# Split weights 128 bytes further on: stationary tiles at multiples of 256 bytes

## The edit

`shift_of` gives the distance, in elements of four bytes, by which a split chunk's tiles lie behind the start of their half. It was 12 in the value stages and 0 elsewhere; it is 32 elsewhere now. So 128 bytes past a multiple of 256 becomes a multiple of 256, for `w_hi` and `w_lo`, in all stages but FV and GV. What is written, read and waited for stays the same, in the same order.

```diff
         def shift_of(c):
 
-            return 12 if any(C0[s] <= c < C0[s] + 4 for s in ("FV", "GV")) else 0
+            return 12 if any(C0[s] <= c < C0[s] + 4 for s in ("FV", "GV")) else 32
 
         def split_half(t, c, j):
```

## The program it belongs to

```python
def first_block(x, ...):
    for layer in range(DEPTH):                      # DEPTH = 2
        h = rms_norm(x, norm_mix_g[layer])
        if layer < N_A_LAYERS:
            x = x + fox_mixer(h, ...)               # h @ w_in, attention, ctx @ w_out
        else:
            x = x + mla_mixer(h, ...)
        x = x + sq_relu_mlp(rms_norm(x, norm_ffn_g[layer]), ffn_w_up[layer], ffn_w_down[layer])
...
    return rms_norm(x, final_norm_g)

def sq_relu_mlp(h, w_up, w_down):                   # w_up 1024 x 4096, w_down 4096 x 1024
    return jnp.square(jax.nn.relu(h @ w_up)) @ w_down

def second_block(x, ...):
    for i in range(DEPTH):
        h = rmsnorm(x, norm_mix_g[i])
...
            x = x + gla_mixer(h, ...)               # i = 0
...
            x = x + short_conv_mixer(h, ...)        # i = 1
        h = rmsnorm(x, norm_ffn_g[i])
        x = x + conv_ffn(h, ffn_w_up[i], ffn_conv_w[i], ffn_w_down[i])   # 1024 x 5632, 2816 x 1024
    return rmsnorm(x, final_norm_g)
```

## The kernel as it stood

| what | before |
|---|---|
| device time, median (lowest to highest) | 1120.26 us (1120.18 to 1120.35) |
| profiled execution, span | 1118.6 us |
| TensorE matmul (PE) busy | 1111.2 us, 99% |
| TensorE weight load (PEld) busy | 1093.5 us, 98% |
| VectorE (DVE) busy | 851.5 us, 76% |
| ScalarE (ACT) busy | 664.8 us, 59% |
| GpSimd (POOL) busy | 252.7 us, 23% |
| chain of waits that ended last | PE 98%, DMA 1% |
| of it lines 772, 774 and 773 | 29% each |
| granted TensorE clock, mean | 1.000 |

### Profiler output for the unedited kernel

One profiled execution on the slowest core, in us unless ns is written; L12 is line 12 of the kernel. 1 busy time (PEld: TensorE's weight loads), 2 busy tenths in 40 slices (PEclk: granted clock), 3 DMA queues, 4 the chain that ended last, 5 costly groups with the idle time before them and its releaser, 6 DMA issues.

```text
span 1118.6 us, 26120 instructions
## 1 busy us (share of the span) xinstructions
PE 1111.2 (99%) x9640; PEld 1093.5 (98%) x9640; DVE 851.5 (76%) x1373; ACT 664.8 (59%) x1113; POOL 252.7 (23%) x248
## 2 busy tenths in 40 slices
PE   9999999999999999999999999999999999999998
PEld 8998999999998999999999999999999999999998
DVE  7776977656687977755587699999668888999854
ACT  6566656545578665644556667666455456666544
POOL 0001400000140600011200363544211034444421
PEclk9999999999999999999999999999999999999999
DMA  9542765655653666565564455664667565665461
GB/s 323 189 151 88 220 196 189 203 197 187 166 161 98 196 199 199 161 223 188 157 188 152 150 173 170 207 201 143 199 203 228 175 213 169 202 204 178 150 211 62
DMA packets 206799, 203.28 MB, mean 182 GB/s; under 512 B 9824, under 2 KB 204768, under 8 KB 206736
## 3 DMA queue, kind: packets, MB, share of 16 engines
q1 hardware_dynamic: 206592, 202.22, 56.9%
q10 hardware_dynamic: 144, 0.20, 0.1%
HBM read 201.35 MB, written 1.05 MB: 181 GB/s over the span
## 4 chain that ended last, share of the span: by engine, by line
PE 98%; DMA 1%; DVE 0%; SPq 0%; issue 0%; ACT 0%
PE gemm L772 29%; PE gemm L774 29%; PE gemm L773 29%; PE gemm L804 2%; PE gemm L806 1%; PE gemm L805 1%; PE gemm L781 1%; PE gemm L783 1%; PE gemm L782 1%; PE score L1017 1%; PE gemm L1029 1%; DMA w_raw<-in_w_first 1%; PE score L1152 0%; PE misc L834 0%; PE gemm L1168 0%; PE score L1240 0%
## 5 line engine op out<-in xcount | busy, mean ns | idle before, releaser
L1756 DVE TENSOR_TENSOR w_lo<-w_raw,w_hi 128x1024 fp32r<-128x1024 f32 (+2 forms) x401 | 478.9, 1200 | 140.2 <-ACT w_hi L1349 138.2
L1349 ACT CAST w_hi<-w_raw 128x1024 fp32r<-128x1024 f32 (+2 forms) x401 | 400.3, 1004 | 142.4 <-PE gemm L774 137.0
L772 PE MATMUL gemm<-act_a,w_hi 128*128 128x256 f32 (+1 forms) x1688 | 467.2, 277 | 1.2 <-DVE act_a L1765 0.8
L774 PE MATMUL gemm<-act_a,w_lo 128*128 128x256 f32 (+1 forms) x1688 | 464.8, 275 | 0.0
L773 PE MATMUL gemm<-act_a,w_hi 128*128 128x256 f32 (+1 forms) x1688 | 464.8, 275 | 0.0
L772 PEld LDWEIGHTS gemm<-act_a,w_hi 128*128 128x128 f32 (+1 forms) x1688 | 316.2, 187 | 5.3 <-issue 2.2
L774 PEld LDWEIGHTS gemm<-act_a,w_lo 128*128 128x128 f32 (+1 forms) x1688 | 316.2, 187 | 0.2
L773 PEld LDWEIGHTS gemm<-act_a,w_hi 128*128 128x128 f32 (+1 forms) x1688 | 316.3, 187 | 0.1
L772 PE MATMUL gemm<-hid,w_hi 128*128 128x256 f32 x864 | 238.2, 276 | 0.0
L774 PE MATMUL gemm<-hid,w_lo 128*128 128x256 f32 x864 | 237.8, 275 | 0.0
L773 PE MATMUL gemm<-hid,w_hi 128*128 128x256 f32 x864 | 237.7, 275 | 0.0
(11 more groups left out here) (303 smaller groups left out, 1443.4 us busy)
## 6 DMA issues: line engine op xcount, KB each, us to landing
w_raw<-in_ffn_w_up SPq DMA_DIRECT2D x76, 1024.0 KB, 5.2
w_raw<-in_ffn_w_down SPq DMA_DIRECT2D x32, 1024.0 KB, 5.2
w_raw<-in_gla_w_in SPq DMA_DIRECT2D x12, 1024.0 KB, 5.3
w_raw<-in_ffn_w_down SPq DMA_DIRECT2D x16, 768.0 KB, 4.6
w_raw<-in_sc_w_in SPq DMA_DIRECT2D x12, 1024.0 KB, 5.2
w_raw<-in_fox_w_in SPq DMA_DIRECT2D x10, 1024.0 KB, 7.4
w_raw<-in_ffn_w_down SPq DMA_DIRECT2D x16, 640.0 KB, 4.3
w_raw<-in_fox_w_out SPq DMA_DIRECT2D x4, 1024.0 KB, 5.1
```

Of the source, the lines that this page charges most:

```text
L772: nc.tensor.matmul(ps, wh[:, k, cols], act[:, k0 + k, 0, :], start=start and k == 0, stop=False)
L774: last = nc.tensor.matmul(ps, wl[:, k, cols], act[:, k0 + k, 0, :], start=False, stop=stop and k == nk - 1)
L1349: nc.scalar.copy(split_half(w_hi, nc_, nj), raw_half(nc_, nj)).then_inc(w_hi_ready, 1)
L1756: nc.vector.tensor_tensor(split_half(w_lo, nc_, nj), raw_half(nc_, nj), split_half(w_hi, nc_, nj).bitcast(F32), ALU.subtract).then_inc(w_l ...
```

## Timing with the edit

New time over old: 1.0279, so slower.

With the split weights 128 bytes further on the kernel takes 1151.62 us (median of 2 runs, 1151.23 to 1152.01) against 1120.26 us before: a ratio of 1.0279, with a 95% interval of 1.0249 to 1.0309. It is 31.4 us slower.

What follows compares the result with a forecast made beforehand. The prediction took TensorE to bound the kernel, with 8304 matmuls in lines 772 to 774 at 0 ns change each, a sum of zero and 1120 us. The range was 1111 to 1130 us, about one ns of spacing either way.

Steps and rivals of the forecast that it cites:

- the term of 0 ns for each of 8304 matmuls: Lines 772 to 774: the moved weights change the matmul spacing by nothing, 8304 times 0 ns, so 1120 us.
- The other half of the argument: Weight tiles' starts: the offset in 64 bytes (0) stays as it was; part of expecting a sum of zero.
- The count of matmuls: Lines 772 to 774: 8304 matmuls with the moved tile as stationary operand, three times 1688 + 864 + 216.
- A weight load of 188 ns, hidden under the matmuls: TensorE's weight loads: 188 ns in both the weight-stationary matmuls and the value stage, hidden under the matmuls.
- TensorE bounds the kernel: Where the change acts: the chain that ended last is TensorE for nearly all of the span.
- each nanosecond of its spacing is worth some 8.3 us: Matmuls of lines 772 to 774: each ns of spacing is 8.3 us, so 2% is 2.7 ns.
- the writers stay off the path: ScalarE and VectorE splits: 1046 and 1249 ns, against about 2.7 us of TensorE per half; both idle between halves.
- the slower side: Whole kernel: slower by over 2%, chance 0.09; strongest way there 25 us, 1145 us.
- weights that meet the reads of the moving activations: Weights at 256 meet reads of activations at 240 in the same memory part: 3 ns a matmul, 25 us, 1145 us.
- weights that meet the splits' writes: Alternative in the same slower case: weights at 256 meet the splits' writes; 3 ns a matmul, 25 us, 1145 us.
- The 3 ns: Slower case: cost for each of the 8304 matmuls, an estimate that no row prices; 25 us in all.

## Review

### Why the prediction was wrong

**The main cause.** How fast back-to-back matmuls follow each other depends on the pair of starts, that of the stationary tile and that of the moving tile, and the change turned a fast pair into a slow one. Moving the weights by 128 bytes took their start from 128 to 0 bytes past a multiple of 256, under activations that stayed at 240, and the spacing of the matmuls from 113.50 to 117.17 ns. Over the 8460 matmuls of the three gemm lines that is 31.0 us of the measured 31.4 us. When the activations were moved by the same 128 bytes as well, the spacing was 113.51 ns and the kernel took 1121.95 us; when the activations alone were moved, in the kernel before, it was 117.16 ns and 1152.78 us. Neither place is slow by itself. In the records the load of the next stationary tile runs while the current matmul does (loads 98% and matmuls 99% of the span), so a conflict between the two reads is the likely way, but no run shows where it arises. With nothing else running on the core, in the 1.6 us from 1138.5 us on, the matmuls were 117.1 ns apart with the slow pair, and in a like stretch of the kernel before 113.3 ns with the fast one. Of the Trainium skill, the page SBUF — State Buffer, section Who interferes with whom, gives TensorE two read ports, one for the moving operand and one for the weight load, and calls them independent. The trace does not agree with reads that leave each other alone: these two stretches differ in the pair of starts only. The same section lets no other engine and no DMA share these ports. The stretch with the slow pair agrees with it: with every other engine and the DMA queues at 0 the matmuls were as far apart as elsewhere in that kernel.

**What failed.** The step that failed is the term of 0 ns for each of 8304 matmuls; it measured 3.67 ns. The prediction put it at nothing because nothing in its rows depends on the place: matmuls were 113.3 ns apart both with weights at 128 under activations at 240 and, in the value stages, with activations at 240 under weights at 176. Those were two pairs out of many, and in other roles; that both are fast shows that fast pairs exist, not that all pairs are. The place was read for each operand by itself ("a weight tile that begins at a multiple of 256"), and it acts only in the pair. The other half of the argument, that the offset within 64 bytes stayed at 0, also fell: weights at 0, 64 and 128, with the same activations at 240, gave 117.17, 119.27 and 113.50 ns. The count of matmuls was right but for the 156 of the latent stages.

**What was also misread.** A weight load of 188 ns, hidden under the matmuls, was taken for a load that costs nothing. The load's record is 187 or 188 ns before and 188 ns after, and the spacing grew all the same. So that a load is hidden, and lasts as long as ever, does not tell that the stream over it keeps its pace.

**What was right.** TensorE bounds the kernel, each nanosecond of its spacing is worth some 8.3 us (3.67 ns gave 31.4 us, 8.6 us each), and the writers stay off the path: 1249 ns on VectorE as before, with more idle time between halves. The prediction named two ways to the slower side, weights that meet the reads of the moving activations and weights that meet the splits' writes, with 3 ns a matmul and 1145 us. The first is the one that the runs point to, at 3.67 ns, since the place of the activations mattered as much as that of the weights; that the two meet in one part of the memory, as it was put, is not shown. The second is ruled out: without any writes the matmuls were still 117.1 ns apart. The 3 ns were a guess that no row priced, and that they came near the measured size is luck; the slower side had a chance of 0.09, although the whole kernel hung on the spacing.

**What stays open.** Which pairs are fast, and by what rule. Of the distances from the stationary to the moving start, 112 bytes is fast with weights as the stationary operand, and 0, 176 and 240 are not; 192 is in the value stages, and 64 is not. Whether the distance counts, or whether both starts lie in the same half of a 256-byte stretch, the runs leave open. A guess that what lies between 112 and 192 would be fast was wrong by nearly 50 us (1169.6 against 1120 us). Other pairs, and whether the rule has the period of 256 bytes in which this is written down, were not tried. The places do not fix the size of a delay either: with both at 240 the spacing was 116.67 ns in the down projections of the first block and 118.3 ns in other long stages. Nor is it settled why moving one of the two split weights costs more (1159.9 and 1160.5 us) than moving both (1151.6 us).

### What to carry to other kernels

Where back-to-back matmuls are the bound, the SBUF start of the stationary tile relative to that of the moving tile is a parameter to measure, and 128 bytes of it can be worth 3%; a round address is no recommendation. Measure the pair again after any change of the allocation, for instance a new buffer ahead of one operand; here a move of both operands by the same 128 bytes was free and a move of one was not. Read its effect from the start-to-start spacing of the matmuls, not from the durations of the loads and not from the busy share of the matmuls, which was 99% throughout.

### What the runs showed of the hardware that had not been expected

The spacing of 128 x 128 by 256 fp32r matmuls went from 113.5 to 119.3 ns by the starts of the operands alone, at the same granted clock and with the same instructions. In the changed kernel the spacing is not longer by a constant: it swings between 114 and 122 ns in a rhythm of seven matmuls, and the other slow kernels have rhythms of their own. The kernel before keeps 113 and 114 ns for 97% of its matmuls in lines 772 to 774; most of the rest come in short groups of slower ones (116 to 120 ns), as nine to ten of them at 463.5 and at 841.7 us, where one stage gives way to the next, and the stream falls back into its even pace by itself. And one badly placed tile in three is enough to take the whole stream out of that pace: with the low weights alone moved the kernel took 1160.5 us, 9 us more than with all of them moved.
